# Reordering the stages of a Fourier/gMLP layer: row loads, Fourier rounds, output chunks and PSUM banks

**Trace summary.** The page is one execution under the profiler, slowest core; times in us unless marked ns, Lnnn a source line. Parts: engine busy times, 40 slices in busy tenths (PEclk is TensorE's granted clock), DMA queues, the critical chain, the costliest instruction groups (busy, mean ns, idle before and its releaser), DMA issues.

```text
span 2045.0 us, 25469 instructions; the slowest of 8 cores (2029.6 to 2045.0 us)
## 1 busy us (share of the span) xinstructions
PE 1543.3 (75%) x8597; PEld 860.3 (42%) x8712; DVE 742.6 (36%) x1470; ACT 808.4 (40%) x1402; POOL 303.9 (15%) x280
## 2 busy tenths in 40 slices
PE   0966666669898987553569899897553588989896
PEld 0964335554444433232444343443223444444442
DVE  0015435441525342533332443434334333343424
ACT  0014536665242434222664343334234662435241
POOL 2000032000203030204001312211103002020202
PEclk9999766789999998776789999998786789999998
DMA  9324529201031213335001121122423001202111
GB/s 200 131 74 137 139 64 161 46 1 42 32 93 42 83 42 90 76 83 124 1 1 42 42 83 63 62 72 63 108 71 99 1 1 42 93 32 93 53 62 63
DMA packets 47135, 143.29 MB, mean 70 GB/s; under 512 B 5664, under 2 KB 7584, under 8 KB 47008
## 3 DMA queue, kind: packets, MB, share of 16 engines
q1 hardware_dynamic: 31744, 110.75, 17.7%
q0 software_dynamic: 9024, 18.32, 5.9%
q10 hardware_dynamic: 6240, 12.58, 1.8%
HBM read 134.79 MB, written 25.17 MB: 78 GB/s over the span
## 4 chain that ended last, share of the span: by engine, by line
PE 59%; DMA 16%; ACT 10%; issue 6%; DVE 5%; POOL 2%; SPq 1%; ACTq 0%; DVEq 0%; POOLq 0%
PE ps L683 22%; PE ps L774 9%; DMA xy<-xu 6%; PE ps L661 4%; DMA AR<-xu 4%; DMA AR<-xs_full 4%; PE ps L742 4%; PE ps L309 4%; PE ps L749 4%; PE ps L599 3%; ACT AR L585 3%; ACT xsr L376 2%; PE ps L465 2%; PE ps L395 2%; POOL AY L754 2%
## 5 line engine op out<-in xcount | busy, mean ns | idle before, releaser
L683 PE MATMUL ps<-hT,w_in_sb 128*128 128x512 bf16 x2637 | 582.4, 379 | 2.7
L683 PEld LDWEIGHTS ps<-hT,w_in_sb 128*128 128x128 bf16 x2688 | 263.1, 98 | 317.1
L774 PE MATMUL ps<-w_out_sb,AY 128*128 128x512 bf16 x756 | 206.8, 433 | 83.4 <-POOL AY L754 46.5
L782 ACT ACTIVATE AY<-xy 128x1024 bf16<-128x1024 f32 x48 | 50.7, 1056 | 383.4 <-DVE xy L778 383.4
L599 PE MATMUL ps<-E_sb,AR 128*128 128x128 bf16 x1024 | 110.9, 265 | 117.6 <-ACT AR L585 73.9
L376 ACT ACTIVATE xsr<-xy 128x1024 bf16<-128x1024 f32 x84 | 88.5, 1054 | 245.5 <-DMA xy<-xu 205.2
L395 PE MATMUL ps<-identb_sb,xsr 128*128 128x128 bf16 x896 | 72.2, 255 | 131.2 <-DVE xsr L384 131.2
L774 PEld LDWEIGHTS ps<-w_out_sb,AY 128*128 128x128 bf16 x768 | 82.2, 109 | 202.0 <-issue 136.9
L778 DVE TENSOR_TENSOR xy<-ps,xy 128x512 f32<-128x512 f32 x96 | 66.4, 692 | 275.4 <-PE ps L774 271.9
L599 PEld LDWEIGHTS ps<-E_sb,AR 128*128 128x128 bf16 x1024 | 90.3, 122 | 140.2 <-issue 130.8
L737 POOL TENSOR_TENSOR AR<-AR 128x512 bf16<-128x512 bf16 x48 | 53.9, 1155 | 554.2 <-DVE AR L732 554.2
(11 more groups left out here) (96 smaller groups left out, 1988.3 us busy)
## 6 DMA issues: line engine op xcount, KB each, us to landing
xy<-xu SPq DMA_DIRECT2D x116, 512.0 KB, 3.9
yu<-xy SPq DMA_DIRECT2D x48, 512.0 KB, 2.8
AY<-w_ada ACTq DMA_DIRECT2D x6, 2048.0 KB, 8.1
xy<-xs_full SPq DMA_DIRECT2D x16, 512.0 KB
AR<-xs_full SPq DMA_DIRECT2D x16, 512.0 KB
w_in_sb<-w_in POOLq DMA_DIRECT2D x16, 512.0 KB, 28.0
w_out_sb<-w_out POOLq DMA_DIRECT2D x24, 256.0 KB, 16.9
AR<-xu SPq DMA_DIRECT2D x12, 512.0 KB
```

The costliest lines, as they stand in the source:

```text
L683: S.pe([lambda e, b=b, kc=kc: e.matmul(ps[b][:], lhsT=w_in_sb[:, kc, off + fc * 128: off + (fc + 1) * 128], rhs=hT0[:, kc, :], start=(kc = ...
L774: S.pe([lambda e, b=b, dmc=dmc, half=half: e.matmul(ps[b][:], lhsT=sma[:, dmc, j * 128:(j + 1) * 128], rhs=w_out_sb[:, dmc, half * 512:(ha ...
```

**Old kernel.**

| | before |
|---|---|
| time, median of 2 runs | 2049.54 us (2048.66 to 2050.43) |
| profiled execution: time, span of the slowest core | 2046.51 us, 2045.0 us |
| spans of the eight cores | 2029.6 to 2045.0 us |
| PE busy | 1543.3 us (75%) |
| PEld busy (weight loads, beside PE) | 860.3 us (42%) |
| ACT busy | 808.4 us (40%) |
| DVE busy | 742.6 us (36%) |
| POOL busy | 303.9 us (15%) |
| DMA, mean | 70 GB/s, 143.29 MB |

**Task.**

```python
def layer(x, c, ...):
    shift, scale, gate = jnp.split(jax.nn.silu(c) @ w_ada + b_ada, 3, axis=-1)
    h = rmsnorm(x, norm_g) * (1.0 + scale[:, None, :]) + shift[:, None, :]
    a, ga, u, v, gb, ma, mb = jnp.split(h @ w_in, IN_SPLITS, axis=-1)   # 512 x5, 1024 x2
    # fourier_branch: real part of the 2-D FFT over sequence and 128 channels of a group, then w_fmix
    y_a = fourier_branch(a, w_fmix, b_fmix) * jax.nn.silu(ga)
    # sgu_branch: layernorm of v, mixed by w_s over chunks of 128 rows, times u
    y_b = sgu_branch(u, v, sgu_ln_g, sgu_ln_b, w_s, b_s) * jax.nn.silu(gb)
    merged = jax.nn.sigmoid(ma) * (y_a @ w_pa) + jax.nn.sigmoid(mb) * (y_b @ w_pb)
    return x + gate[:, None, :] * (merged @ w_out)      # and a final rmsnorm
```

**Patch.** Pass A makes the gate's diagonal first in each step, loads the first rows of stage B (`rowsB(0)`) in its step before the last, through four buffers instead of two, and transposes them before its last step. The Fourier stage no longer drains after a round: the list of pending `final` calls runs on over all eight rounds, two first transforms are made ahead, and the one for round ci+2 follows the channels of round ci; `final` has banks 6 and 7 to itself and the others share banks 0 to 5, until the stage ends. In stage B `out_point(0)` moves behind the matmuls of v, and `out_point(1)` between those of gb and ga.

```diff
--- before.py
+++ after.py
@@ -234,9 +234,10 @@
     sems = {n: es.enter_context(nc.semaphore(n)) for n in semnames}
 
     bank_ctr = [0]
+    bank_ring = list(range(8))
 
     def newbank():
-        b = bank_ctr[0] % 8
+        b = bank_ring[bank_ctr[0] % len(bank_ring)]
         bank_ctr[0] += 1
         return b
 
@@ -472,6 +473,9 @@
                      reads=[("ps", b)], writes=[("A", g) for g in range(4)] + [("Y", g) for g in range(1, 4)],
                      phase=[("AYU", PA)])
 
+        def rowsB(t):
+            return [xu.ap()[u * UT + t * 512 + j * 128: u * UT + t * 512 + (j + 1) * 128, :] for j in range(4)]
+
         def fe2A(s):
             fe2(hTs[s % 2], "hT%d" % (s % 2), u, phase=[("AR", PA)] if s % 2 == 1 else ())
 
@@ -489,12 +493,16 @@
             fe1(rowsA(1), FE_RING_A, [("AR", PA)])
         gsteps = 8 // NS
         for s in range(NS):
+            for q in range(gsteps):
+                gate_pre(s * gsteps + q)
             if s + 1 < NS:
                 fe2A(s + 1)
+            else:
+                fe2(hT0, "hT0", u)
             if s + 2 < NS:
                 fe1(rowsA(s + 2), FE_RING_A, [("AR", PA)])
-            for q in range(gsteps):
-                gate_pre(s * gsteps + q)
+            elif s + 2 == NS:
+                fe1(rowsB(0), FE_RING_A, [("AR", PA)])
             passA_mm(s)
             for q in range(gsteps):
                 gate_post(s * gsteps + q)
@@ -515,11 +523,6 @@
 
         if stage == 2:
             return
-        def rowsB(t):
-            return [xu.ap()[u * UT + t * 512 + j * 128: u * UT + t * 512 + (j + 1) * 128, :] for j in range(4)]
-
-        fe1(rowsB(0), FE_RING_B)
-        fe2(hT0, "hT0", u)
         if stage == 31:
             return
 
@@ -609,30 +612,36 @@
                                                                              bias=bfm_sb[:, g:g + 1]),
                          reads=[("ps", bF), "tabs"], writes=[("Y", g)], phase=[("AYU", PF)])
 
-            LAG = 3
-            pend = []
-            bF = None
+            return channel, final
+
+        LAG = 3
+        pend = []
+        bFs = {}
+
+        fin_ctr = [0]
+
+        def do_final(item):
+            fin, pk, pr, ci = item
+            if pk % 4 == 0:
+                bFs[ci] = 6 + fin_ctr[0] % 2
+                fin_ctr[0] += 1
+            fin(pk, pr, bFs[ci])
+
+        bank_ring[:] = [0, 1, 2, 3, 4, 5]
+        s2stage(0)
+        s2stage(1)
+        for ci in range(8):
+            channel, final = chanfinal(ci)
             for k2l in range(8):
                 r = channel(k2l)
-                pend.append((k2l, r))
+                pend.append((final, k2l, r, ci))
                 if len(pend) > LAG:
-                    pk, pr = pend.pop(0)
-                    if pk % 4 == 0:
-                        bF = newbank()
-                    final(pk, pr, bF)
-            while pend:
-                pk, pr = pend.pop(0)
-                if pk % 4 == 0:
-                    bF = newbank()
-                final(pk, pr, bF)
-
-        s2stage(0)
-        for ci in range(8):
-            if NG == 2 and ci + 1 < 8:
-                s2stage(ci + 1)
-            chanfinal(ci)
-            if NG == 1 and ci + 1 < 8:
-                s2stage(ci + 1)
+                    do_final(pend.pop(0))
+            if ci + 2 < 8:
+                s2stage(ci + 2)
+        while pend:
+            do_final(pend.pop(0))
+        bank_ring[:] = list(range(8))
 
         if stage == 3:
             return
@@ -655,7 +664,6 @@
                 pending[j][1]()
 
         for t in range(4):
-            out_point(0)
             for j in range(4):
                 b = newbank()
                 S.pe([lambda e, b=b, kc=kc, j=j: e.matmul(ps[b][:], lhsT=hT0[:, kc, j * 128:(j + 1) * 128],
@@ -685,11 +693,12 @@
                      reads=HK + ["w_in"], writes=[("ps", b)])
                 return b
 
-            out_point(1)
+            out_point(0)
             for fc in range(4):
                 b = fm_group(GB_OFF, fc)
                 S.op("act", lambda e, b=b, fc=fc: e.activation(out=sgb[:, fc, :], in_=ps[b][:], func=AF.Silu),
                      reads=[("ps", b)], writes=[("sgb", fc)], phase=phB)
+            out_point(1)
             for fc in range(4):
                 b = fm_group(GA_OFF, fc)
                 S.op("act", lambda e, b=b, fc=fc: e.activation(out=sga[:, fc, :], in_=ps[b][:], func=AF.Silu),
```

**After the run.** Run time went down by 10.7%.

The changed kernel takes 1835.06 us (median of 11 runs) against 2049.54 us, 214 us less; the ratio of the runs in the fast state is 0.8931, with a 95% interval of 0.8899 to 0.8962 (the two medians alone give 0.895). The prediction said 1863 us and 1812 to 1925 us. The profile now shows core 3, the slowest.

The account below looks back on a forecast made before the run. TensorE sets the pace but waits in three stretches: output chunks 60 us, end of pass A 60 us, Fourier stage 66 us. Together 186 us off 2049.5 gives 1863 us, range 1812 to 1925 us.

Parts of the forecast that it names:

- The output chunks: Tiles of stage B: v's matmuls fill nine waits for GpSimd's last sum, about 42 us plus 18 us of slow matmuls: 60 us.
- The Fourier stage: Drain after each of eight rounds is filled with the next round: 30 us in first unit, 18 in each other, 66 us.
- ScalarE then limits: Fourier stage without the drain: ScalarE sets its pace, estimated 86 us in second and third units, 125 us in the first.
- Pass A: End of pass A, second and third units: earlier loads and transposes 21 us twice, earlier gate multiplication 9 us twice; together 60 us.
- the row loads: End of pass A, second and third units: earlier loads cut TensorE's 27 us idle to 6 us, 21 us twice.
- the gate's diagonal ahead of the normalisation: Pass A on VectorE: its 77.8 us wait mostly moves to the next transposes, but earlier chunks, stores and loads gain 9 us twice.
- The counter-case: Row loads stall ScalarE in pass A, six banks throttle the Fourier stage by 120 us: near 2110 us; slower given 0.02.

**Why the prediction was right, and where its sizes were off.**

The main cause of the 214 us is that TensorE no longer stands at three kinds of places, and that little of this was given back elsewhere. The order of the instruction streams did nearly all of it; the separate banks carry 11 us, and the two further buffers are counted with the row loads. Undone one by one, the move of the output chunks cost 56 us, the old pass A 81 us and the old Fourier stage 70 us, together 207 us. The forecast was a gain of 186 us, and nearly all of what it missed lies in pass A.

- The output chunks were forecast at 60 us, nine waits of 4.7 us for GpSimd's last sums with some 2 us of slow matmuls after each. With the chunks put back the kernel took 1891.5 us, 56 us more, and the wait was 46.5 us in ten places again. Right in mechanism and size. The Trainium skill states, in "Perfetto Trace Analysis", section "Matmul Optimizations", that the matmul engine scales its power with utilisation, so that matmuls should run back to back. The trace agrees: behind a wait of 4.71 us the same 16 matmuls took 5.30 to 6.57 us, and 3.62 us without one.
- The Fourier stage was forecast at 66 us, 30 us in the first unit and 18 us in each of the others, because the drain after each round is filled with the next. The traces show 29.3, 17.8 and 18.0 us. That the two 18 us agree so well is partly luck: the 104 us from which the estimate of 86 us was taken began with 6 us that belong to the loaded rows, the end of the wait for them and their transposes, and the change moves these into pass A. The stage itself took 98.9 and 99.1 us before and 81.1 us after, so that two errors of 5 us cancel. With only the drain back the kernel took 1893.7 us, 59 us more. Of the 20.6 us that this drain costs in the second unit some 8 us are matmuls at a lower clock (TensorE busy 58.5 us at 0.77 instead of 50.2 us at 0.85), which the forecast did not name here. Of the gains the forecast named the drain alone; the banks carry 11 us of their own, the difference to the kernel with the drain and one ring of eight banks (1904.9 us). That ScalarE then limits is borne out only in part: it is busy 67 of 81 us in the second unit, while TensorE's waits there end on VectorE's evictions (16.0 us) for about as long as on ScalarE's (14.9 us). Which of the two sets the pace of the stage was not tried.
- Pass A was the mis-sized term. It was forecast at 60 us: 21 us twice for the row loads, 9 us twice for the gate's diagonal ahead of the normalisation, nothing for the first unit. It measured 81 us by time and 88 us by the traces' stages. The diagonal alone, put back behind the loads, cost 28 us and not 18: 16.4 and 12.9 us in the second and third units. The path that the forecast named is there, since chunks and their stores come earlier and so do the loads behind them; in the second unit it is 28.7 us from one step's loads to the next instead of 34.6 us. Its size was too small: in the second unit TensorE waits 13.4 us less, and only the other 3 us are slow matmuls. The row loads are the other 53 us, by difference. In the second and third units they brought 21 and 24 us, as forecast; TensorE still waits 2.97 and 3.11 us for those transposes, where 6 us were kept. In the first unit, which the sum left out, TensorE had waited 13.60 us for them as well, and its pass A went from 301.9 to 288.9 us.
- The counter-case, that six banks throttle the Fourier stage by 120 us and the row loads stall ScalarE, didn't come. The stage became 65 us shorter with six banks, and with four instead of six the kernel took 1844.4 us, 9 us more. The transposes of the loaded rows wait 3 us, and no stretch without matmuls stands in place of the old one.

**What to carry to other kernels.**

Where each engine runs its stream in program order, look at every wait of the busiest engine and ask which later work needs none of what it waits for; moving that work ahead took some 10% off here without removing any work. A small operation that another engine's wait hangs on (the gate's diagonal) belongs ahead of those that wait for a transfer. Price each wait with the slow matmuls that follow it, and go through every repetition of a stage, the first one too.

**What the runs showed of the hardware that was not expected.**

The same four row loads took less than half the time where they went out earlier, ahead of a weight load instead of behind it. In the kernel before, the weight load for the merge goes out at 930.15 us on GpSimd's queue and the rows from 934.32 us; ScalarE takes up the fourth block of 128 rows at 955.60 us, 21 us later. The DMA view of 930 to 957 us, queue by queue (packets, MB, share of 16 engines):

```profile
q0 software_dynamic: 1152, 2.10, 50.3%
q1 hardware_dynamic: 720, 2.62, 29.2%
```

In the changed kernel the rows go out from 833.33 us, the weight load comes behind, and the fourth is taken up at 842.66 us, 9 us later; the same view of 833 to 846 us has only the queue of the rows:

```profile
q1 hardware_dynamic: 864, 3.15, 68.6%
```

The rows also have four buffers there instead of two, and no run changes one without the other. The first two blocks have a buffer in either kernel, though, and ScalarE takes them up 11.9 and 14.5 us after the rows go out in the kernel before (946.25 and 948.82 us), 4.3 and 6.5 us in the changed one (837.62 and 839.79 us). So 8 of the 12 us do not come from the buffers, and the weight load is the likely cause, which no run removes by itself. The Trainium skill states, in "DMA: Bandwidth & Descriptors", section "Issuing engines are not separate DMA queues", that transfers from all engines end on the same 16 DMA engines and interleave. The first of these views agrees, with the weights on one queue and the rows on another and half of the engines' time going to the weights.

The other surprise is that keeping two banks for the accumulations, and so leaving six to the rest, was 11 us faster than one ring of all eight, even with the drain in place. In the trace of the ring of eight the first unit's final transforms wait 44.9 us for ScalarE's evictions, with two kept apart 16.0 us, though there they wait 13.2 us instead of 0.6 us for VectorE's. The gain was measured with the drain after each round; without the drain a ring of eight was not run.
